# Moving the convolution taps and gating of the second feed-forward's passes

**Profile.** How to read it: one execution, slowest core, us unless ns; L and a number is a source line. 1 busy time by engine, 2 the same in 40 slices (tenths; PEclk the granted TensorE clock), 3 DMA queues, 4 the chain that set the end, 5 groups by cost and what they waited for, 6 DMA issues and landing times.

```text
span 2571.2 us, 30572 instructions
## 1 busy us (share of the span) xinstructions
PE 2554.5 (99%) x12114; PEld 2138.1 (83%) x12114; DVE 2253.4 (88%) x1825; ACT 1515.2 (59%) x1401; POOL 3.5 (0%) x8
## 2 busy tenths in 40 slices
PE   9999999999999999999999999999999999999998
PEld 8888888888888888888888888888888888888887
DVE  7889999999958998779998878797799987799888
ACT  6555666567646555446565566536566555465654
POOL 0000000000000000000000000000000000000000
PEclk9999999999999999999999999999999999999999
DMA  7565555555664555555555564544455645555554
GB/s 246 178 229 175 198 184 197 195 199 194 224 218 174 203 213 199 195 196 196 205 207 194 185 229 162 173 138 176 152 197 180 213 164 213 197 212 180 197 219 141
DMA packets 71923, 497.97 MB, mean 194 GB/s; under 512 B 8183, under 2 KB 9432, under 8 KB 12648
## 3 DMA queue, kind: packets, MB, share of 16 engines
q1 hardware_dynamic: 71784, 496.06, 54.8%
HBM read 493.93 MB, written 2.10 MB: 193 GB/s over the span
## 4 chain that ended last, share of the span: by engine, by line
PE 92%; DVE 4%; issue 1%; ACT 1%; DMA 1%; SPq 0%; DVEq 0%; ACTq 0%
PE acc L2905 29%; PE acc L2912 14%; PE acc L2847 9%; PE acc L2930 9%; PE acc L2924 9%; PE acc L2926 9%; PE acc L2855 5%; DVE w_lo L1606 2%; PE acc L3047 1%; ACT w_hi L870 1%; PE acc L3279 1%; PE acc L3055 1%; PE aux L3361 1%; PE aux L3420 1%; PE aux L3537 1%
## 5 line engine op out<-in xcount | busy, mean ns | idle before, releaser
L870 ACT ACTIVATE w_hi<-raw 128x2048 fp32r<-128x2048 f32 (+1 forms) x499 | 954.0, 1912 | 654.8 <-PE acc L2905 248.5
L1606 DVE TENSOR_TENSOR w_lo<-raw,w_hi 128x2048 fp32r<-128x2048 f32 (+1 forms) x499 | 1135.8, 2281 | 170.1 <-ACT w_hi L870 162.9
L2905 PE MATMUL acc<-w_hi,xa 128*128 128x512 f32 x2176 | 515.8, 389 | 0.0
L2905 PEld LDWEIGHTS acc<-w_hi,xa 128*128 128x128 f32 x2176 | 408.1, 188 | 84.7
L2912 PE MATMUL acc<-w_lo,xa 128*128 128x512 f32 x1088 | 268.8, 389 | 0.0
L2847 PE MATMUL acc<-xa,w_hi 128*128 128x512 f32 x1056 | 254.1, 393 | 0.0
L2912 PEld LDWEIGHTS acc<-w_lo,xa 128*128 128x128 f32 x1088 | 204.2, 188 | 42.4
L2847 PEld LDWEIGHTS acc<-xa,w_hi 128*128 128x128 f32 x1056 | 194.9, 188 | 39.3 <-issue 0.7
L2905 PE MATMUL acc<-w_hi,hid 128*128 128x512 f32 x768 | 182.9, 390 | 0.0
L2905 PEld LDWEIGHTS acc<-w_hi,hid 128*128 128x128 f32 x768 | 143.7, 188 | 29.8
L870 ACT ACTIVATE w_hi<-w_sum 128x2048 fp32r<-128x2048 f32 x52 | 99.9, 1920 | 111.0 <-PE acc L2905 41.3
(11 more groups left out here) (447 smaller groups left out, 3571.2 us busy)
## 6 DMA issues: line engine op xcount, KB each, us to landing
raw<-in_w_in SPq DMA_DIRECT2D x158, 1024.0 KB, 4.8
raw<-in_w_gate_up SPq DMA_DIRECT2D x88, 1024.0 KB, 4.8
raw<-in_w_down SPq DMA_DIRECT2D x88, 1024.0 KB, 4.9
raw<-in_w_up SPq DMA_DIRECT2D x87, 1024.0 KB, 4.8
raw<-in_w_out SPq DMA_DIRECT2D x32, 1024.0 KB, 4.8
raw<-in_w_uq SPq DMA_DIRECT2D x3, 1024.0 KB, 4.8
h_tok<-in_x_tok SPq DMA_DIRECT2D x1, 2048.0 KB, 9.3
raw<-in_w_ukv SPq DMA_DIRECT2D x4, 512.0 KB, 3.7
```

What stands on the lines that cost most here:

```text
L870: act.activation(hi_part(u, run)[:, 0:kt * P], raw_of(u)[:, 0:kt * P], ACT.Copy).then_inc(hi_made, splits(u, run))
L1606: dve.tensor_tensor(lo_part(u, run)[:, 0:kt * P], raw_of(u)[:, 0:kt * P], hi_part(u, run)[:, 0:kt * P], ALU.subtract).then_inc(lo_made, sp ...
L2905: last = pe.matmul(acc[:, bank(t + c)], a, w, start=(first and k == 0 and half == 0), stop=False, skip_group_check=more)
```

**Starting point.**

| what | value |
|---|---|
| time, median of 3 runs | 2574.11 us (2573.19 to 2574.48) |
| time of the profiled execution | 2572.96 us |
| its span | 2571.2 us |
| granted TensorE clock, mean | 0.999 of full speed |
| TensorE matmul busy | 2554.5 us (99%) |
| VectorE busy | 2253.4 us (88%) |
| ScalarE busy | 1515.2 us (59%) |
| DMA | 497.97 MB, mean 194 GB/s |

**Reference program.**

```python
def _dwconv_centred(x, w, b):
    k = w.shape[0]
    half = k // 2
    s = x.shape[1]
    xp = jnp.pad(x, ((0, 0), (half, half), (0, 0)))
    return sum(xp[:, j:j + s] * w[j] for j in range(k)) + b

        hn = _rmsnorm(h, pre_ffn_gain[l])
        gu = hn @ w_up[l]
        g = _dwconv_centred(gu[..., :D_FF], ffn_conv_w[l], ffn_conv_b[l])
        u = gu[..., D_FF:]
        f = (jax.nn.gelu(g, approximate=True) * u) @ w_down[l]
        h = h + _rmsnorm(f, post_ffn_gain[l])
```

**Patch.** In the passes with an earlier pass to gate, the backward taps stay at form GATE_2, and the forward taps move behind the fourth weight sum at form GM_3. The plain tiles' gating, which the first pass of a group carries, moves from forms GM_5 to UP_1 to later ones: scaling to GM_6, middle tap to GM_3, outer taps to GM_2, gelu to GM_7, product to UP_1, rounding to GM_4, and the low part to UP_2 of the second pass. At the start of the down-projection, ScalarE's rounding of the last hidden tile goes behind the rounding of the weight sum for M_5, and VectorE's low part of that tile goes behind the low part of the same sum.

```diff
--- before.py
+++ after.py
@@ -1468,6 +1468,11 @@
                     act.wait_ge(lo_used, u + form + 1)
                     act.activation(halves_2[:, n], acc[:, bnk], ACT.Copy, scale=r_ff[:, n % 2:n % 2 + 1]).then_inc(snapped, 1)
 
+                def last_high(i):
+                    m = GT - 4 + i
+                    act.wait_ge(op_f32, v0 + m + 1)
+                    act.activation(hid[:, m, 0:S], tmp[:, 3], ACT.Copy).then_inc(op_hi, 1)
+
                 def last_tile(i, between=None):
 
                     u, m = u2 + 2 * i, GT - 4 + i
@@ -1480,8 +1485,8 @@
                     split(u + 4)
                     act.wait_ge(gate_in, g0 + m + 1)
                     act.activation(tmp[:, 2], tmp[:, 2], ACT.Gelu_apprx_tanh).then_inc(gate_out, 1)
-                    act.wait_ge(op_f32, v0 + m + 1)
-                    act.activation(hid[:, m, 0:S], tmp[:, 3], ACT.Copy).then_inc(op_hi, 1)
+                    if i < 3:
+                        last_high(i)
 
                 if g:
                     split(u0 + 2)
@@ -1514,20 +1519,20 @@
                             up_state(u, GM_5, bank(t + 2), 3)
                             if p:
                                 pass_middle(p - 1)
-                            else:
-                                head_middle()
                         if form == GM_6:
                             up_state(u, GM_6, bank(t + 3), 2)
                         if form == GM_2:
                             if p:
                                 pass_gelu(p - 1)
-                            else:
-                                head_gelu()
                         if form == UP_1:
                             if p:
                                 pass_high(p - 1)
-                            else:
-                                head_high()
+                        if form == GM_3 and p == 0:
+                            head_middle()
+                        if form == GM_7 and p == 0:
+                            head_gelu()
+                        if form == GM_4 and p == 0:
+                            head_high()
                 act.sem_inc(small_made, 4 * FF2_PASSES)
                 split(u2 + 2)
                 pass_middle(FF2_PASSES - 1)
@@ -1557,6 +1562,8 @@
                             first_out(u, t, 3, M_7, 2 * p, 1)
                         if p or form != PLAIN_1:
                             split(u + form + 2)
+                        if p == 0 and form == PLAIN_2:
+                            last_high(3)
                         if g == 0 and form == M_6:
                             first_out(u, t, 3, M_6, 2 * p + 1, 0)
                         if g and p == 0 and form == MIXED:
@@ -2598,9 +2605,11 @@
                         dve.wait_ge(op_hi, v0 + i + 1)
                         dve.tensor_tensor(hid[:, i, S:2 * S], x[:, 2], hid[:, i, 0:S], ALU.subtract).then_inc(op_lo, 1)
 
-                def pass_taps(p):
-
-                    for back in (1, 0):
+                def pass_taps(p, backs=(1, 0)):
+
+                    for back in backs:
+                        if back == 0:
+                            step.wait()
                         for n in range(4):
                             m = 2 + 4 * p + n
                             k = g * GT + m
@@ -2613,8 +2622,6 @@
                             else:
                                 y = hid_f[:, m, S:2 * S - 1]
                                 dve.scalar_tensor_tensor(y, x[:, 1:S], column("ffn_conv_w", k + 2 * FT), y, ALU.mult, ALU.add).then_inc(gate_in, 1)
-                        if back:
-                            step.wait()
 
                 def pass_product(p):
 
@@ -2679,29 +2686,30 @@
                             weight_sum(u, 2)
                         if form == GM_5:
                             weight_sum(u, 3)
-                            if p == 0:
-                                head_scaled()
-                        if form == GATE_2:
-                            if p:
-                                pass_taps(p - 1)
-                            else:
-                                head_taps()
+                        if form == GATE_2 and p:
+                            pass_taps(p - 1, (1,))
+                        if form == GM_6 and p == 0:
+                            head_scaled()
                         if form == GM_3:
                             weight_sum(u, 4)
+                            if p:
+                                pass_taps(p - 1, (0,))
+                        if form == GM_2 and p == 0:
+                            head_taps()
                         if form == GM_7:
                             if g == 0 and p == 0:
                                 dve.wait_ge(diag_made, 6)
                             up_sum(p, GM_2, 0, 0, 1)
                             if p:
                                 pass_product(p - 1)
-                            else:
-                                head_product()
                         if form == UP_1:
                             up_sum(p, GM_4, 1, 1, 4)
                             if p:
                                 pass_low(p - 1)
                             else:
-                                head_low()
+                                head_product()
+                        if form == UP_2 and p == 1:
+                            head_low()
                         if form == GM_4:
                             if p + 1 < FF2_PASSES:
                                 weight_sum(u + GATE_FORMS, 1)
@@ -2725,7 +2733,6 @@
                 weight_sum(u1, 1)
                 split(u1 + M_1)
                 last_product(3)
-                last_low(3)
 
                 def out_sum(c, k):
                     if c == COLS - 1 and k == 0:
@@ -2799,6 +2806,8 @@
                             weight_sum(u, 2)
                         if p or form != PLAIN_1:
                             split(u + form + 2)
+                        if form == PLAIN_2 and p == 0:
+                            last_low(3)
                         if form == M_1 and p == 0:
                             weight_sum(u, 2)
                         if g and form == M_5:
```

**Estimate beforehand.** The prediction took TensorE to bound the kernel: 12.6 us of new waits less 6.9 us saved makes 5.7 us more, from 2574.1 to 2579.8, rounded down to 2579.5 us, range 2571 to 2583.

**Effect.** About level: a run takes 0.34% more time than it did.

| | before | after |
|---|---|---|
| time, median of 6 runs each | 2573.02 us (2572.53 to 2574.48) | 2581.56 us (2578.62 to 2585.81) |
| span of the profiled execution | 2571.2 us | 2581.6 us |
| TensorE matmul busy | 2554.5 us | 2556.8 us |
| VectorE busy | 2253.4 us | 2254.0 us |
| ScalarE busy | 1515.2 us | 1515.2 us |

The ratio is 1.0034, with a 95% interval of 1.0024 to 1.0045: 8.5 us slower. The instructions are the same on every engine; what differs is mainly their waits, and 2.3 us of TensorE's busy time. The forecast was 2579.5 us within 2571 to 2583.

The account below looks back on a forecast made before the run.

Parts of the forecast that it names:

- The gelu ahead of the copy: Form UP_1, six later passes: TensorE waits 2.0 us for ScalarE's copy, 2.1 with restart, adding 12.6 us in all.
- What the change saves: Second feed-forward: TensorE's waits for late low parts go, giving back 6 x 0.4, about 2.6 and about 1.9: 6.9 us.
- 2.6 us for the first passes: Two first passes: the plain tiles' taps leave the place before the late low part, giving back about 2.6 us.
- 1.9 us for the down-projections: Down-projections' first weight sum: rounding it ahead of the last tile gives back about 1.9 us.
- The sum: Whole kernel: 12.6 - 6.9 = 5.7 us more, from 2574.1 to 2579.8, rounded down to 2579.5 us.
- The way to the other side: UP_1: forward taps end by about 2300.5, copy in time, only 6.9 us count: 2567 us; faster by over 0.2% 0.11.

**Why the prediction was right.**

The forecast was 2579.5 us, 5.4 us above the 2574.1 us then known; measured were 2581.56 us against 2573.02 us, 8.5 us more. The main cause of the slowdown is that the forward taps, moved behind the fourth weight sum, delay a gelu that stands in ScalarE's queue ahead of the copy for which TensorE waits in the form UP_1, one of the eleven weight-block products of a pass: six waits of 1.9 us each, 11.2 us in the trace, 13.0 us with what the restart costs (6 x 2.16). Moving these taps alone brought six such waits and 2586.86 us; putting them back, with the rest of the change kept, brought 2569.28 us; moving only the gelu behind the copy brought 2571.21 us.

- *The gelu ahead of the copy.* This step held nearly to the tenth. The forecast had the second half of UP_1 start 2.0 us late and 2.1 us with the restart; 2.03 us and 2.16 us were measured. It came from reading the queues in issue order: the diff moved the taps on VectorE, but left the gelu that consumes them at its place in ScalarE's order. "PSUM — Partial Sum Buffer" in the Trainium skill, section "Engine vs sequencer instructions", states that the queues of ScalarE and VectorE are strictly first in, first out. The trace agrees: in the second pass of the second group ScalarE sat idle for 3.61 us ahead of the gelu, and for the last 2.0 us of that the accumulator that it was to copy next was ready.
- *What the change saves.* The forecast had 6.9 us, and the runs show about 6.2 us. At the form GM_2, six stalls of 0.41 us and two of about 1.3 us are gone, as it said. But it put nearly all other waits for low parts, 1.9 us, down to the first weight sum of the down-projections. The trace of the kernel before shows where they really stand:

```profile
1895.56 0.73 PE L2930 MATMUL acc<-w_lo,s_hi 128*128 128x512 f32 x2 [0.62 <-DVE w_lo L1606]
1899.59 1.20 PE L2930 MATMUL acc<-w_lo,xa 128*128 128x512 f32 x4 [1.02 <-DVE w_lo L1606]
2254.20 1.20 PE L2930 MATMUL acc<-w_lo,xa 128*128 128x512 f32 x4 [1.02 <-DVE w_lo L1606]
2462.94 1.20 PE L2930 MATMUL acc<-w_lo,s_hi 128*128 128x512 f32 x4 [0.15 <-DVE w_lo L1606]
2477.35 1.20 PE L2930 MATMUL acc<-w_lo,s_hi 128*128 128x512 f32 x4 [0.52 <-DVE w_lo L1606]
```

  The 0.62 us at 1895.56 belong to form GM_3 in the first pass of the first group, so the plain tiles' later gating takes them away (with the taps moved alone, 0.61 us stood there still), and only 0.15 and 0.52 us lie in a down-projection, of which a wait of 0.27 us remains after the change. The later gating also has a price: in the same pass the low products of GM_7 and GM_4, which came without a wait before, come 0.25 and 0.1 us late after the change, 0.6 us with the slow restart:

```profile
1902.35 1.21 PE L2939 MATMUL acc<-w_lo,f_hi 128*128 128x512 f32 x4
1910.78 1.20 PE L2939 MATMUL acc<-w_lo,xa 128*128 128x512 f32 x4
```

  How far the profiled execution of the changed kernel lies behind that of the kernel before, matmul by matmul, gives the savings: the first passes of the two groups save 1.6 us (1.9 to 0.3 us behind) and 1.2 us (6.9 to 5.7), the down-projections 0.3 us (7.2 to 6.9) and 0.6 us (11.0 to 10.4). These 3.7 us are also what the same stretch gains with the taps put back and the rest of the change kept (685.1 instead of 688.9 us). With GM_2 in the later passes, 2.5 us, the change saves 6.2 us. The forecast's 2.6 us for the first passes were nearly right (2.8), its 1.9 us for the down-projections twice what came (0.9).
- *The sum.* 13.0 - 6.2 = 6.8 us by the measured terms, where the forecast had 12.6 - 6.9 = 5.7 us. From the first pass to the last low product of the down-projections (2562.13 - 1873.26 before, 2572.55 - 1875.15 after) the profiled execution took 8.5 us longer. The next point gives 1.6 us of the rest, and 0.1 us stays open.
- *What the forecast did not have.* TensorE's granted clock fell to half after one of the six waits in the profiled execution. The restarts of the first group's three passes show the price; the first is the one with the fall:

```profile
1950.12 2.58 PE L2914 MATMUL acc<-w_hi,xa 128*128 128x512 f32 x8 [1.86 <-ACT halves L1469]
...
1996.49 2.12 PE L2914 MATMUL acc<-w_hi,xa 128*128 128x512 f32 x8 [1.86 <-ACT halves L1469]
...
2041.30 2.11 PE L2914 MATMUL acc<-w_hi,xa 128*128 128x512 f32 x8 [1.87 <-ACT halves L1469]
```

  From the first to the second restart 46.37 us pass, from the second to the third 44.81 us: the fall cost 1.6 us. The six runs point the same way: 2578.62 us at a mean granted clock of 0.999, 2580.47 to 2583.36 us at 0.998, 2585.81 us at 0.996. The run with the clock of the kernel before is 5.6 us slower than that kernel's median, near the forecast's 5.7 us; single runs spread by more than the 1.1 us between 5.7 and 6.8, so part of that closeness is luck. So the clock accounts for the rest in the profiled execution; that it does so in the median of the six runs is inferred, and not shown: the mean is too coarse to count falls (the profiled execution with the taps moved alone had one fall and shows 0.999), and no run took the falls away while leaving the waits. Another 1.9 us of the profiled spans' difference lie ahead of the second feed-forward (its first pass starts at 1875.15 instead of 1873.26 us), in unchanged work: at 453.67 and 542.38 us TensorE waited 0.58 and 0.65 us for VectorE, which had stood idle for 2.03 and 2.10 us until a weight block landed (0.55 and 0.88 us at the same places in the kernel before). Single runs of the kernel before also spread by 2 us.
- *The way to the other side.* The forecast named taps that end early enough for the copy as the way to about 2567 us. With the taps ahead of the weight sum that condition was met, and the kernel took 2571.83 us, since the late taps have a second price that the forecast did not count: UP_1's low part stands behind them on VectorE, and came 0.70 us late there. With the taps as changed and the gelu behind the copy it came 0.72 us late, 0.85 us with the restart, in each of the six passes. In the changed kernel this lay hidden under the longer wait.

**What to carry to other kernels.**

When work moves later on one engine, follow its consumers on the other engines in their issue order: an operation that now waits holds back everything behind it in its queue, here a copy that had nothing to do with the moved taps. Where a filler is moved from ahead of one critical step, price what it stands ahead of next. VectorE has 41.6 us of work in passes of 43.1 us, and each later place tried here made some other product late: the taps UP_1's low part, the plain tiles' gating those of GM_7 and GM_4. A gap of tenths of a microsecond on the bounding engine is worth removing only if no other gap is bigger than it afterwards: here 0.41 us went and 2.16 us came.

**What the runs showed of the hardware that was not expected.**

A wait of 1.9 us can cost more than itself. The granted clock of TensorE in stretches of the changed kernel: ahead of the first wait in UP_1, in it, after its end, and later. Columns: stretch and its length, then busy us (and instructions) of TensorE, its weight loads, VectorE, ScalarE and GpSimd, the granted clock, the DMA engines' share and GB/s.

```profile
1946.20:1948.20 2.00, 2.00 (x10) 1.36 (x8) 2.00 (x5) 0.00 (x0) 0.00 (x0) 1.00 0.94 389
1948.20:1950.10 1.90, 0.06 (x1) 0.00 (x0) 1.90 (x2) 1.67 (x3) 0.00 (x0) 1.00 0.20 82
1950.10:1951.90 1.80, 1.78 (x7) 1.49 (x8) 0.44 (x1) 1.77 (x1) 0.00 (x0) 0.90 0.38 55
1951.90:1954.90 3.00, 3.00 (x8) 2.35 (x8) 3.00 (x3) 1.91 (x1) 0.00 (x0) 0.50 0.77 317
1955.00:1960.00 5.00, 5.00 (x23) 4.13 (x22) 4.79 (x4) 2.99 (x2) 0.00 (x0) 1.00 0.79 239
```

TensorE ran at 2.4 GHz without a gap, stood still for 1.9 us, went on at 2.4 GHz for some 1.4 us (the mean of 0.90 over the 1.8 us after the restart says how long), and then fell to 1.2 GHz for about 3 us. The same wait in the second group's second pass was followed by no fall:

```profile
2308.20:2310.10 1.90, 0.11 (x1) 0.00 (x0) 1.90 (x2) 1.61 (x3) 0.00 (x0) 1.00 0.27 112
2310.20:2315.00 4.80, 4.80 (x21) 3.98 (x22) 3.44 (x4) 3.65 (x2) 0.00 (x0) 1.00 0.67 220
```

With the taps moved alone the fall came once too, after the fourth of the six waits, at 2313 us:

```profile
2311.70:2312.70 1.00, 0.94 (x4) 0.81 (x5) 0.48 (x1) 1.00 (x2) 0.00 (x0) 1.00 0.00 0
...
2313.70:2314.70 1.00, 1.00 (x4) 0.81 (x3) 1.00 (x1) 0.00 (x0) 0.00 (x0) 0.50 0.61 238
...
2316.70:2318.00 1.30, 1.30 (x7) 1.09 (x6) 1.30 (x2) 0.31 (x2) 0.00 (x0) 1.00 0.70 170
```

So equal waits are not equal in cost from one to the next: one of six was followed by a fall in each of the two traces. This fits the wider spread of the changed kernel, 7.2 us over six runs against 2.0 us before, but does not show its cause: with the taps moved alone, and the same six waits, four runs spread by 2.7 us. In the three kernels without these waits (taps put back; gelu behind the copy and taps ahead of the weight sum, both with six waits of some 0.55 us), the profiled mean clock was 0.999 as before, and the granted clock has no fall between 20 and 2550 us.
